# A hybrid decoder trunk on eight cores: the attention branch ahead of the recurrent projection, and its gating between the steps of the LRU scan

## The chip, the cores and the metric

One Trainium2 chip, all 8 cores, each with its own engines: PE (TensorE), ACT (ScalarE), DVE (VectorE), POOL (GpSimd) and SP (SyncE). Every core runs the same program on its own prompt sequence and its own 16 of the 128 sample sequences; the cores exchange nothing. The metric is the device time of the slowest core in microseconds; less is better.

## The reference, cut to what matters

One inference step of a decoder of two layers. A prompt group (8 sequences of 2048 positions) and a sample group (128 sequences of 4 positions, with states and key/value caches from before) go through the same layers, width 1024:

```
h = RMSNorm(x);  [x_r | q | k | v | g_A | g_B] = h @ W_in
branch A: x_r -> causal conv, width 4 -> RG-LRU (gates r, i: 8 blocks of 128 x 128; then a scan over positions)
branch B: attention in a window of 128, 8 query heads on 2 key/value heads, sinks, position bias
m = (sigmoid(g_A) * (A @ W_A) + sigmoid(g_B) * (B @ W_B)) @ W_out
x = x + RMSNorm(m);  then x = x + RMSNorm(ConvFFN(RMSNorm(x)))
```

The LRU computes r and i as sigmoids, a = exp(c r), mult = sqrt(1 - a^2), and scans h_t = a_t h_(t-1) + mult i x_t. The outputs are the two groups' activations and all states: the LRU's, the convolutions', and the caches of the last 128 keys and values.

## The kernel before

A core takes its prompt in four passes of 512 positions (`TP`); in pass 0 its 64 sample positions (`NS`) ride along as 64 more columns. In each pass both layers are run, so there are eight layer-passes (`do_layer`). Activations lie with the 1024 features in eight chunks of 128 partitions and the positions along the free side; a projection of one chunk is a group of eight matmuls, 128 x 512, summed in one of eight PSUM banks, and ACT evacuates it (`proj`, line 499, whose matmul is L506).

The program is a list of operations in one order (`Sched`). Each engine executes its own operations strictly in that order; an operation waits by semaphore for what wrote its inputs and for the readers of what it overwrites, tracked by address in granules of 256 bytes, so that tiles which share addresses wait for one another. PSUM banks are handed out in rotation (`Banks`). So where a line stands in the program decides what it is queued behind on its engine.

Weights come in blocks of 512 columns, 8 KB per partition, through five slots (`WStream`): the block sequence is written out in `layer_block_keys` (line 230), POOL issues the load of block n when block n-5 has been released, and the load itself waits for PE's last read of the slot.

A layer-pass runs in this order up to the FFN:

- RMSNorm, then (lines 662 to 702) x_r: in pass 0 first the states, loaded to `stout` and transposed by PE (L667, L675); then the projection of x_r to `XR` (L693), and a copy of its last columns, `convhist` (L699), on DVE.
- q (L711), k (L725) and v (L739); in pass 0 also the samples' new rows, `kvnew` (L756), which SP stores with 32 small DMAs (L761, L762), followed by two copies in HBM of the rest of the caches (L765, L766).
- The LRU in four steps of two chunks, in double buffers. `convS(g)`: eight DVE operations (L780, L783) and two bf16 copies `xcb` on ACT (L794). `gatesS(g)`: four gate matmuls (L804) and four sigmoids (L806). `expS(g)`: exponentials and logarithms on ACT (L815, L821, L824) and two squares on DVE. `dveS(g)`: per chunk two products and the scan on DVE (L834, L836, L839) and the copy `lro` on ACT (L853). The order is written out in lines 861 to 876: step g's `dveS` stands behind `convS(g+1)` and `gatesS(g+1)`. Sigmoid and exponential lie in different tables, so ACT loads a table twice per step. Behind it, states are transposed and stored (in pass 0 and pass 3).
- Attention: in pass 0 first the caches, through one buffer `cstage` (L890, PE transposes L897, then L903 and a cast to `Vs`, L904). Then `attn_waves` over 32 units (64 in pass 0): score matmul, bias and row minimum on DVE, exponential on ACT, transposes, product with V. The working sets share addresses with the LRU's second buffer, `cstage` with its first.
- Gating (lines 959 to 999): per half of the columns, four weight blocks are taken together; per chunk there are four matmul groups (g_A, lro by W_A, g_B, attn by W_B: L979), two sigmoids (L986, L988), two products and a sum (L990, L992, L994) to `merged`.
- The output projection, and behind it the FFN, which the change does not touch.

Of the kernel before, what the change touches and what calls it, by code (L numbers as in the profile page):

```python
# [229 lines left out]
def layer_block_keys(l):  # L230
    ks = [("win", l, 0), ("win", l, 1), ("win", l, 2), ("win", l, 3), ("win", l, 4)]
    for hf in range(2):
        ks += [("wlo", l, hf), ("win", l, 5 + hf), ("wao", l, hf), ("win", l, 7 + hf)]
# [4 lines left out]
    return ks


def build():
# [413 lines left out]
    def do_layer(p, l, T, subs, has_s, last_pass, XRs):  # L655
        if True:
# [6 lines left out]
            if has_s:
                S.add("sp", lambda e, l=l: e.dma_start(out=stout[0:48, 0:D], in_=st_c[l]), writes=["stout"], dsem="stin")
                for c in range(NCH):
                    b = banks.alloc()
                    S.add("pe", lambda e, b=b, c=c: e.transpose(ps_t[b][:, 0:48], stout[0:48, c * 128:(c + 1) * 128], identf[0:48, 0:48]),  # L667
                          reads=["stout", "identf"], writes=[PSR(b)])
                    S.add("act", lambda e, b=b, c=c: e.copy(out=XRs[:, c, :, 0:3], in_=ps_t[b][:, 0:48].rearrange("p (b k) -> p b k", k=3)),
                          writes=[PSR(b), ("XR", c)])  # L670
                    banks.free(b)
                S.add("sp", lambda e, l=l: e.dma_start(out=stout[0:16, 0:D], in_=st_h[l]), writes=["stout"], dsem="stin")
                for c in range(NCH):
                    b = banks.alloc()
                    S.add("pe", lambda e, b=b, c=c: e.transpose(ps_t[b][:, 0:16], stout[0:16, c * 128:(c + 1) * 128], identf[0:16, 0:16]),  # L675
                          reads=["stout", "identf"], writes=[PSR(b)])
                    S.add("act", lambda e, b=b, c=c: e.copy(out=h0s[:, c, :], in_=ps_t[b][:, 0:16]), writes=[PSR(b), "h0s"])
                    banks.free(b)

            if p == 0:  # L680
                S.add("dve", lambda e: e.memset(XR[:, :, 0:3], 0.0), writes=XRall)
            else:
                S.add("dve", lambda e, l=l: e.tensor_copy(out=XR[:, :, 0:3], in_=convhist[l][:]),
                      reads=[("convhist", l)], writes=XRall)
            for blk in range(2):
                wt, wres = W.get((p, "win", l, blk))
                wv = wt[:].rearrange("p (k n) -> p k n", n=512)
                for cc in range(4):
                    c = blk * 4 + cc

                    def ev(b, c0, n, c=c):
                        if c0 == 0:
                            S.add("act", lambda e: e.copy(out=XR[:, c, 3:3 + TP], in_=ps_t[b][:, 0:TP]), writes=[PSR(b), ("XR", c)])  # L693
                        else:
                            S.add("act", lambda e: e.copy(out=XRs[:, c, :, 3:7], in_=ps_t[b][:, 0:NS].rearrange("p (b t) -> p b t", t=4)),
                                  writes=[PSR(b), ("XR", c)])
                    proj(wv, wres, cc * 128, h, HR, NCH, subs, ev)
                W.release()
            S.add("dve", lambda e, l=l: e.tensor_copy(out=convhist[l][:], in_=XR[:, :, TP:TP + 3]), reads=XRall, writes=[("convhist", l)])  # L699
            if has_s:  # L700
                S.add("dve", lambda e: e.tensor_copy(out=cs_stage[:].rearrange("p c (b k) -> p c b k", k=3), in_=XRs[:, :, :, 4:7]),
                      reads=XRall, writes=["cs_stage"])

# [185 lines left out]
            if has_s:  # L889
                S.add("sp", lambda e, l=l: e.dma_start(out=cstage[:], in_=ck[l].rearrange("b k d -> k b d")), writes=["cstage"], dsem="stin3")  # L890
                for bb in range(NB):
                    b = banks.alloc()

                    def tr(e, b=b, bb=bb):
                        r = None
                        for kv in range(2):
                            r = e.transpose(ps_t[b][:, kv * 128:(kv + 1) * 128], cstage[:, bb, kv * 128:(kv + 1) * 128], identf[:])  # L897
                        return r
                    S.add("pe", tr, reads=["cstage", "identf"], writes=[PSR(b)])
                    S.add("act", lambda e, b=b, bb=bb: e.copy(out=kTs[:, :, bb, 0:128], in_=ps_t[b][:, 0:256].rearrange("p (v k) -> p v k", k=128)),  # L900
                          writes=[PSR(b), "kTs"])
                    banks.free(b)
                S.add("sp", lambda e, l=l: e.dma_start(out=cstage[:], in_=cv[l].rearrange("b k d -> k b d")), writes=["cstage"], dsem="stin3")  # L903
                S.add("dve", lambda e: e.tensor_copy(out=Vs[:], in_=cstage[:]), reads=["cstage"], writes=["Vs"])  # L904
                for kv in range(2):
                    def ev(b, c0, n, kv=kv):
                        S.add("act", lambda e: e.copy(out=kTs[:, kv, :, 128:132], in_=ps_t[b][:, 0:NS].rearrange("p (b t) -> p b t", t=4)),
                              writes=[PSR(b), "kTs"])
                    proj(wkv, wkv_res, kv * 128, h, HR, NCH, [(TP, NS)], ev)
                S.add("pool", lambda e, l=l: e.dma_start(out=Vn4[:], in_=o_sv[l][:, 124:128, :].rearrange("b t d -> t b d")),  # L910
                      reads=[("dram", "osv", l)], writes=["Vn4"], dsem="vn4")
                for kv in range(2):
                    S.add("dve", lambda e, kv=kv: e.tensor_copy(
                        out=qTs[:, kv, :, :].rearrange("p b (g t) -> p b g t", t=4),
                        in_=qT[:, kv * 4:kv * 4 + 4, TP:TP + NS].rearrange("p g (b t) -> p b g t", t=4)),
                        reads=[("qT", kv * 4 + g) for g in range(4)], writes=["qTs"])
            W.release()

            units = []
            for hh in range(8):  # L920
                kv = hh // 4
                grp = {}
                for j in range(4):
                    first_blk = (p == 0 and j == 0)
                    if first_blk:
                        kap = kT[:, kv, 128:256]
                        bias_ap = biasp[:, hh, 128:256]
                        vbl = [(Vt[:, 1, kv * 128:(kv + 1) * 128], 0, 128)]
                        NK = 128
                    else:  # L930
                        kap = kT[:, kv, j * 128:j * 128 + 256]
                        bias_ap = biasp[:, hh, :]
                        vbl = [(Vt[:, j, kv * 128:(kv + 1) * 128], 0, 128), (Vt[:, j + 1, kv * 128:(kv + 1) * 128], 128, 128)]
                        NK = 256

                    def evp(ob, hh=hh):
                        S.add("act", lambda e: e.copy(out=attn[:, hh, 0:TP], in_=ps_t[ob][:, 0:TP]), writes=[PSR(ob), ("attn", hh)])
# [346 lines left out]
```

How the kernel before makes its waits and increments, by code:

```python
        def run(engine, ename):  # L125
            waited = {}
            for op in by_eng[ename]:
                need = {}
                for d in op.deps:
                    p = ops[d]
                    if p.eng == "pe" and ename == "pe" and p.dsem is None:
                        continue
                    sem, val = p.sidx
                    k = id(sem)
                    if waited.get(k, 0) >= val:
                        continue
                    if k not in need or need[k][1] < val:
                        need[k] = (sem, val)
                for k, (sem, val) in need.items():
                    engine.wait_ge(sem, val)
                    waited[k] = val
                r = op.fn(engine)
                insts = r if isinstance(r, (list, tuple)) else [r]
                if op.dsem is not None:
                    assert len(insts) == op.ninst, (len(insts), op.ninst)
                    for i in insts:
                        i.then_inc(op.sidx[0], 16)
                elif op.signals:
                    insts[-1].then_inc(op.sidx[0], 1)
            if ename == "sp":
                for k, (sem, val) in final_waits.items():
                    engine.wait_ge(sem, val)
```

## Time and profile before

| | |
|---|---|
| median of 3 runs (lowest to highest) | 4682.65 us (4681.45 to 4682.89) |
| the profiled execution, and its span | 4682.71 us, 4681.1 us |
| spans of the eight cores | 4654.2 to 4681.1 us |
| mean granted TensorE clock, as a share of 2.4 GHz | 0.776 to 0.779 |
| busy: PE, DVE, ACT, POOL | 2930.1, 2069.2, 2261.0, 802.8 us |
| chain that ended last | PE 42%, DVE 18%, ACT 15%, issue 10%, DMA 9% |

The trace is that of the slowest core, core 5. Busy time is the sum of the durations of an engine's instructions; a share of the span is a mean over stages with different limits. The chain is followed back from the last instruction, at each step to what released it. "issue" is time in which an engine waited for nothing that the profile shows. A row of the timeline has the start, the time until the last of its instructions ended, engine, line and operation, count, and in brackets how long the engine had been idle and what released it.

### The profile page before, as it was taken

What the parts mean: (1) busy time and instruction counts of PE and PEld (TensorE: products, weight loads), DVE (VectorE), ACT (ScalarE), POOL (GpSimd) and SP (SyncE); (2) the same over time, 40 slices, a digit from 0 to 9 for tenths busy, and PEclk for the clock granted to TensorE, in tenths of its full rate; (3) what the DMA queues carried; (4) which work ended last, traced back from release to release, by engine and by line L of the source; (5) the groups of instructions that cost most, each with busy time, mean ns of one, the idle gap of its engine ahead of it and who ended that gap; (6) DMA issues with size and microseconds to landing.
All of it is one profiled execution on the core that took longest, in us unless ns stands there. A gap on an engine that the chain in (4) does not pass through costs nothing.

```text
span 4681.1 us, 57234 instructions; the slowest of 8 cores (4654.2 to 4681.1 us)
## 1 busy us (share of the span) xinstructions
PE 2930.1 (63%) x15302; PEld 1369.2 (29%) x15302; DVE 2069.2 (44%) x3905; ACT 2261.0 (48%) x4567; POOL 802.8 (17%) x2040
## 2 busy tenths in 40 slices
PE   5156666427665637774778637863777457782786
PEld 2033333213332313331333313321333223331333
DVE  1542562443454152734365163825273254716272
ACT  2463453454554263645465272736363364627273
POOL 0010121000122000320033001510142001410041
PEclk9558778657777758886788858986888768885898
DMA  6215335312444424572167504662457305660454
GB/s 125 57 28 93 64 70 101 73 48 37 83 77 76 101 36 75 101 131 45 37 108 128 110 6 90 109 114 40 77 96 134 83 3 106 116 117 13 90 103 87
DMA packets 114468, 373.49 MB, mean 80 GB/s; under 512 B 14232, under 2 KB 29160, under 8 KB 113640
## 3 DMA queue, kind: packets, MB, share of 16 engines
q0 software_dynamic: 90688, 328.31, 39.9%
q1 hardware_dynamic: 23464, 41.53, 3.0%
q8 instruction: 130, 2.13, 0.2%
q14 instruction: 186, 1.52, 0.1%
HBM read 685.83 MB, written 20.35 MB: 151 GB/s over the span
## 4 chain that ended last, share of the span: by engine, by line
PE 42%; DVE 18%; ACT 15%; issue 10%; DMA 9%; POOL 3%; SPq 1%; DVEq 1%; ACTq 0%; POOLq 0%
PE ps L506 26%; PE ps L979 10%; DVE xc L783 3%; DMA wslot<-win_r 3%; ACT Sbuf L549 2%; DVE x L494 2%; ACT Uv L1057 2%; ACT Ug L1057 2%; DVE mbuf L492 2%; DVE h L483 2%; PE ps L575 2%; DVE xc L839 2%; PE ps L606 1%; DMA o_sf<-stout 1%; DVE cvv L1064 1%
## 5 line engine op out<-in xcount | busy, mean ns | idle before, releaser
L506 PE MATMUL ps<-h,wslot 128*128 128x512 bf16 (+1 forms) x5536 | 1232.2, 387 | 181.4 <-DMA wslot<-wup_r 57.8
L506 PEld LDWEIGHTS ps<-h,wslot 128*128 128x128 bf16 x5536 | 539.1, 102 | 873.4 <-issue 313.2
L506 PE MATMUL ps<-A,wslot 128*128 128x512 bf16 (+1 forms) x2560 | 476.3, 350 | 95.5 <-DVE A L1071 95.5
L1064 DVE SCALAR_TENSOR_TENSOR cvv<-Uv,smalls,cvv 128x512 f32<-128x512 f32 x512 | 383.5, 749 | 312.8 <-ACT cvv L1058 284.4
L1064 DVE SCALAR_TENSOR_TENSOR cvg<-Ug,smalls,cvg 128x512 f32<-128x512 f32 x512 | 385.1, 752 | 64.6 <-ACT cvg L1058 34.5
L492 DVE TENSOR_TENSOR mbuf<-mbuf,rstd 128x512 f32<-128x512 f32 (+1 forms) x128 | 89.8, 702 | 676.2 <-ACT rstd L470 676.2
L979 PE MATMUL ps<-h,wslot 128*128 128x512 bf16 (+1 forms) x1280 | 292.8, 377 | 94.3 <-DMA wslot<-win_r 94.3
L506 PEld LDWEIGHTS ps<-A,wslot 128*128 128x128 bf16 x2560 | 219.2, 100 | 352.9 <-issue 123.0
L804 PE MATMUL ps<-xcb,gatesw 128*128 128x512 bf16 (+1 forms) x160 | 61.4, 545 | 372.7 <-ACT xcb L794 372.7
L575 PE MATMUL ps<-identb,Pn 128*128 128x128 bf16 (+1 forms) x624 | 109.2, 263 | 273.9 <-ACT Pn L559 263.6
L1130 ACT ACTIVATE sq<-ps 128x512 bf16<-128x512 f32 x80 | 41.7, 521 | 400.2 <-PE ps L506 400.2
L1061 POOL COPY ffnhist<-Uv 128x2 f32<-128x2 f32 x256 | 115.5, 451 | 679.1 <-ACT Uv L1057 679.1
L1057 ACT COPY Uv<-ps 128x512 f32<-128x512 f32 x256 | 149.0, 582 | 163.8 <-POOL Uv L1053 91.1
L1058 ACT ACTIVATE cvv<-ps,smalls 128x512 f32<-128x512 f32 x256 | 199.5, 779 | 29.7 <-ACT Uv L1057 1.2
L1058 ACT ACTIVATE cvg<-ps,smalls 128x512 f32<-128x512 f32 x256 | 199.5, 779 | 24.7 <-ACT Ug L1057 1.1
L465 PE MATMUL ps<-sq,ones_b 128*128 128x512 bf16 (+1 forms) x320 | 94.2, 426 | 164.3 <-ACT sq L497 149.1
L1057 ACT COPY Ug<-ps 128x512 f32<-128x512 f32 x256 | 149.8, 585 | 89.5 <-POOL Ug L1053 71.1
L211 POOL DMA_DIRECT2D wslot<-win_r x144 | 76.2, 539 | 642.7 <-PE ps L979 331.0
L979 PEld LDWEIGHTS ps<-h,wslot 128*128 128x128 bf16 x1280 | 116.2, 104 | 239.3 <-issue 139.5
L1071 DVE TENSOR_TENSOR A<-cvv,ggb 128x512 bf16<-128x512 f32 x256 | 175.2, 684 | 24.3 <-ACT ggb L1069 24.3
L483 DVE SCALAR_TENSOR_TENSOR h<-x,smalls,rstd 128x512 bf16<-128x512 f32 (+1 forms) x128 | 94.0, 765 | 201.4 <-ACT rstd L470 150.6
L530 POOL COPY Sbuf<-sinks 128x1 f32<-128x1 f32 (+1 forms) x320 | 54.6, 182 | 735.8 <-ACT Pn L559 328.0
(169 smaller groups left out, 4511.8 us busy)
## 6 DMA issues: line engine op xcount, KB each, us to landing
wslot<-wup_r POOLq DMA_DIRECT2D x256, 512.0 KB, 11.6
wslot<-win_r POOLq DMA_DIRECT2D x144, 512.0 KB, 7.7
wslot<-wdn_r POOLq DMA_DIRECT2D x128, 512.0 KB, 8.9
wslot<-wlo_r POOLq DMA_DIRECT2D x32, 512.0 KB, 7.5
wslot<-wao_r POOLq DMA_DIRECT2D x32, 512.0 KB, 9.4
wslot<-wout_r POOLq DMA_DIRECT2D x32, 512.0 KB, 12.9
tok<-xp SPq DMA_DIRECT2D x4, 2048.0 KB, 7.9
yp<-tok SPq DMA_DIRECT2D x4, 2048.0 KB, 6.6
```

The source lines that it names most:

```text
L465: S.add("pe", lambda e, b=b, c0=c0, n=n, c=c: e.matmul(ps_t[b][:, 0:n], ones_b[:], sq[:, c, c0:c0 + n], start=(c == 0), stop=(c == NCH - 1 ...
L483: S.add("dve", lambda e, c=c: e.scalar_tensor_tensor(out=h[:, c, 0:T], in0=x[:, c, 0:T], scalar=smalls[l][:, gcol + c:gcol + c + 1], in1=r ...
L492: S.add(eng, lambda e, c=c: e.tensor_tensor(out=mbuf[:, c, 0:T], in0=mbuf[:, c, 0:T], in1=rstd[:, 0:T], op=ALU.mult), reads=["rstd"], writ ...
L506: r = e.matmul(ps_t[b][:, 0:n], wt[:, k, col:col + 128], rhs[:, k, c0:c0 + n], start=(k == 0), stop=(k == nk - 1))
L575: r = e.transpose(tps[0:nk, vi * 128:vi * 128 + NQ], Pn[si][0:NQ, k0:k0 + nk], identb[0:NQ, 0:NQ])
L783: S.add("dve", lambda e, c=c, cc=cc, k=k, xo=xo, wcol=wcol: e.scalar_tensor_tensor(out=xo[:, cc, 0:TP], in0=XR[:, c, k:k + TP], scalar=wco ...
L979: r = e.matmul(ps_t[bk][:, 0:n], wv_[:, k, col:col + 128], src[:, k, c0:c0 + n], start=(k == 0), stop=(k == NCH - 1))
L1057: S.add("act", lambda e: e.copy(out=Ub[:, 2:2 + TP], in_=ps_t[b][:, 0:TP]), writes=[PSR(b), Ures])
L1058: S.add("act", lambda e: e.activation(out=cvb[:, 0:TP], in_=ps_t[b][:, 0:TP], func=AF.Identity, scale=wsc(2, jj), bias=bsc(jj)), reads=[SM ...
L1061: S.add("pool", lambda e, Ub=Ub, jj=jj: e.tensor_copy(out=ffnhist[l][:, jj, :], in_=Ub[:, TP:TP + 2]), reads=[Ures], writes=[("ffnhist", l)])
L1064: S.add("dve", lambda e, Ub=Ub, cvb=cvb, jj=jj, k=k: e.scalar_tensor_tensor(out=cvb[:, 0:TP], in0=Ub[:, k:k + TP], scalar=wsc(k, jj), in1= ...
L1071: S.add("dve", lambda e: e.tensor_tensor(out=A[:, j, 0:TP], in0=cvv[ci][:, 0:TP], in1=ggb[ci][:, 0:TP], op=ALU.mult), reads=[("cvv", ci), ...
```

## The change

The blocks for q, k, v and the whole of attention, with the cache loads of pass 0, are moved ahead of the state loads and the projection of x_r; the block sequence of the weights is changed to match. The half of the gating that needs attention's output (g_B and W_B) is cut out of the loop at the end and becomes `b_unit(oc)`, one per chunk of 128 output columns: eight g_B matmuls, eight W_B matmuls, a sigmoid on ACT, a product on DVE that writes `merged`. Two such units stand behind each `gatesS(g)`. The loop at the end keeps the g_A half and adds its product to `merged`. The sigmoid's buffer `sgB2` lies at other addresses than `sgB` did.

```diff
 def layer_block_keys(l):
-    ks = [("win", l, 0), ("win", l, 1), ("win", l, 2), ("win", l, 3), ("win", l, 4)]
-    for hf in range(2):
-        ks += [("wlo", l, hf), ("win", l, 5 + hf), ("wao", l, hf), ("win", l, 7 + hf)]
+    ks = [("win", l, 2), ("win", l, 3), ("win", l, 4), ("win", l, 0), ("win", l, 1)]
+    ks += [("wao", l, 0), ("win", l, 7), ("wao", l, 1), ("win", l, 8)]
+    ks += [("wlo", l, 0), ("win", l, 5), ("wlo", l, 1), ("win", l, 6)]
...
+    sgB2 = [mk("sgB2_%d" % i, [128, TP], F32, RA + 32768 + i * 2048, key=("sgB2", i)) for i in range(2)]
...
             rmsnorm_to_h(l, SM_NMP, T, subs, squares_done=(l > 0))
 
-            XRall = keys("XR", NCH)
...
             for blk in (2, 3):
...
+            if has_s:
+                S.add("sp", lambda e, l=l: e.dma_start(out=cstage[:], in_=ck[l].rearrange("b k d -> k b d")), writes=["cstage"], dsem="stin3")
...
+            W.release()
...
+            attn_waves(units)
+
+            XRall = keys("XR", NCH)
+            if has_s:
+                S.add("sp", lambda e, l=l: e.dma_start(out=stout[0:48, 0:D], in_=st_c[l]), writes=["stout"], dsem="stin")
...
+            for blk in range(2):
+                wt, wres = W.get((p, "win", l, blk))
...
+            S.add("dve", lambda e, l=l: e.tensor_copy(out=convhist[l][:], in_=XR[:, :, TP:TP + 3]), reads=XRall, writes=[("convhist", l)])
...
+            def b_unit(oc):
+                hf, cc = oc // 4, oc % 4
+                if bst["hf"] != hf:
+                    if bst["hf"] >= 0:
+                        W.release()
+                        W.release()
+                    bst["wao"] = W.get((p, "wao", l, hf))
+                    bst["wgB"] = W.get((p, "win", l, 7 + hf))
+                    bst["hf"] = hf
...
+                for (c0, n) in subs:
...
+                    S.add("pe", mkmm(bgB, v_gB, h, cc * 128, c0, n), reads=[wgB_res] + HR, writes=[PSR(bgB)])
+                    S.add("pe", mkmm(bB, v_ao, attn, cc * 128, c0, n), reads=[wao_res] + AR, writes=[PSR(bB)])
+                    S.add("act", lambda e, gi=gi, bgB=bgB, n=n: e.activation(out=sgB2[gi][:, 0:n], in_=ps_t[bgB][:, 0:n], func=AF.Sigmoid),
+                          writes=[PSR(bgB), ("sgB2", gi)])
+                    S.add("dve", lambda e, gi=gi, bB=bB, oc=oc, c0=c0, n=n: e.tensor_tensor(out=merged[:, oc, c0:c0 + n], in0=sgB2[gi][:, 0:n], in1=ps_t[bB][:, 0:n], op=ALU.mult),
+                          reads=[("sgB2", gi)], writes=[PSR(bB), ("merged", oc)])
...
             convS(0)
             gatesS(0)
+            b_unit(0)
+            b_unit(1)
             convS(1)
             expS(0)
             gatesS(1)
+            b_unit(2)
+            b_unit(3)
             dveS(0)
             convS(2)
             expS(1)
             gatesS(2)
+            b_unit(4)
+            b_unit(5)
             dveS(1)
             convS(3)
             expS(2)
             gatesS(3)
+            b_unit(6)
+            b_unit(7)
             dveS(2)
             expS(3)
             dveS(3)
+            W.release()
+            W.release()
...
             for hf in range(2):
                 wlo_t, wlo_res = W.get((p, "wlo", l, hf))
                 wgA_t, wgA_res = W.get((p, "win", l, 5 + hf))
-                wao_t, wao_res = W.get((p, "wao", l, hf))
-                wgB_t, wgB_res = W.get((p, "win", l, 7 + hf))
...
-                        S.add("dve", lambda e, gi=gi, oc=oc, c0=c0, n=n: e.tensor_tensor(out=merged[:, oc, c0:c0 + n], in0=t1b[gi][:, 0:n], in1=sgB[gi][:, 0:n], op=ALU.add),
-                              reads=[("t1b", gi), ("sgB", gi)], writes=[("merged", oc)])
...
+                        S.add("dve", lambda e, gi=gi, oc=oc, c0=c0, n=n: e.tensor_tensor(out=merged[:, oc, c0:c0 + n], in0=t1b[gi][:, 0:n], in1=merged[:, oc, c0:c0 + n], op=ALU.add),
+                              reads=[("t1b", gi)], writes=[("merged", oc)])
```

## Rows read from the trace of the kernel before

**Rows 1.** Busy time by stretch, six layer-passes to the output projection: from:to length, engines.

```profile
2119.50:2347.40 227.90, 133.02 (x609) 58.52 (x610) 92.81 (x193) 108.85 (x239) 18.53 (x57) 0.71 0.25 44
...
sum 1370.10, PE 802.06 PEld 351.97 DVE 557.89 ACT 653.79 POOL 109.83; mean PE 133.68 PEld 58.66 DVE 92.98 ACT 108.97 POOL 18.31
```

**Rows 2.** The same view, pass 1 layer 1: projections, LRU, attention, gating.

```profile
core 5: us, PE busy (x) PEld busy (x) DVE busy (x) ACT busy (x) POOL busy (x), PEclk, DMA share, GB/s
2119.50:2156.30 36.80, 36.04 (x176) 17.40 (x176) 0.79 (x5) 12.14 (x22) 4.39 (x9) 0.96 0.65 111
2156.30:2224.40 68.10, 9.80 (x24) 2.73 (x24) 48.46 (x69) 43.89 (x64) 1.09 (x3) 0.53 0.10 18
2224.40:2272.20 47.80, 25.10 (x152) 11.94 (x153) 27.02 (x96) 41.40 (x135) 5.29 (x31) 0.50 0.00 1
2272.20:2347.40 75.20, 62.08 (x259) 26.46 (x258) 16.54 (x24) 11.42 (x18) 7.76 (x15) 0.89 0.33 62
```

**Rows 3.** Chain of waits, inside the gating: start, length, what.

```profile
2302.91 15.72 DMA wslot<-win_r
```

**Rows 4.** Timeline of PE, the projections of pass 1 layer 1.

```profile
2119.50 32.55 PE L506 MATMUL ps<-h,wslot 128*128 128x512 bf16 x144 [8.02 <-DVE XR L683]
```

**Rows 5.** Timeline of PE: gating's start, a later group, the output projection's start.

```profile
2272.24 3.62 PE L979 MATMUL ps<-h,wslot 128*128 128x512 bf16 x8
...
2277.45 1.89 PE L979 MATMUL ps<-h,wslot 128*128 128x512 bf16 x8
...
2347.37 2.97 PE L506 MATMUL ps<-merged,wslot 128*128 128x512 bf16 x13 [1.91 <-DVE merged L994]
```

**Rows 6.** Timeline of the LRU, pass 1 layer 1: conv starts, gates, products.

```profile
2162.42 0.54 DVE L780 TENSOR_SCALAR xc<-XR,smalls 128x512 f32<-128x512 f32 x1
...
2163.35 1.86 PE L804 MATMUL ps<-xcb,gatesw 128*128 128x512 bf16 x4 [7.81 <-ACT xcb L794]
...
2179.27 0.55 DVE L780 TENSOR_SCALAR xc<-XR,smalls 128x512 f32<-128x512 f32 x1
...
2190.97 0.69 DVE L836 TENSOR_TENSOR ii<-ii,rr 128x512 f32<-128x512 f32 x1 [0.81 <-ACT rr L824]
...
2194.93 0.63 ACT L853 CAST lro<-xc 128x512 bf16<-128x512 f32 x1
...
2196.62 0.55 DVE L780 TENSOR_SCALAR xc<-XR,smalls 128x512 f32<-128x512 f32 x1 [0.46 <-ACT lro L853]
```

**Rows 7.** Instructions by line: g_B's sigmoid, its product; busy, mean ns.

```profile
L992 DVE TENSOR_TENSOR sgB<-sgB,ps 128x512 f32<-128x512 f32 x80 | 47.4, 593 | 232.0 <-PE ps L979 232.0
...
L988 ACT ACTIVATE sgB<-ps 128x512 f32<-128x512 f32 x80 | 41.8, 523 | 231.3 <-PE ps L979 230.1 <-DVE sgB L992 0.8
```

**Rows 8.** Busy time by stretch, pass 0: both layers, then layer 0's stages.

```profile
73.40:435.90 362.50, 186.05 (x1288) 99.11 (x1289) 131.78 (x393) 165.73 (x487) 26.01 (x93) 0.68 0.28 55
835.50:1189.10 353.60, 185.03 (x1288) 98.29 (x1289) 132.06 (x393) 165.09 (x486) 25.49 (x92) 0.68 0.25 56
...
114.70:206.90 92.20, 9.54 (x38) 3.77 (x37) 64.28 (x145) 50.01 (x81) 0.66 (x1) 0.52 0.26 50
206.90:258.40 51.50, 12.29 (x72) 9.77 (x70) 2.62 (x4) 8.70 (x22) 2.07 (x10) 0.60 0.41 108
258.40:338.80 80.40, 45.26 (x297) 25.41 (x298) 43.08 (x193) 70.02 (x297) 9.87 (x56) 0.50 0.01 1
```

**Rows 9.** SP's queue in pass 0 layer 0; landing times of L766, L890, L903.

```profile
116.53 0.32 SPq L761 DMA_DIRECT2D o_sk<-kvnew  x1
...
129.40 0.58 SPq L766 DMA_DIRECT2D o_sv<-cv  x1
...
221.47 0.41 SPq L890 DMA_DIRECT2D cstage<-ck  x1
...
DMA to landing us min/median/max: 14.9/19.3/23.8
...
DMA to landing us min/median/max: 8.3/9.3/10.4
...
DMA to landing us min/median/max: 13.1/15.0/16.8
```

**Rows 10.** DMA issues: weight blocks of W_in, size of one, median us to landing.

```profile
wslot<-win_r POOLq DMA_DIRECT2D x144, 512.0 KB, 7.7
```

More of the change, by code:

```diff
@@ L660, in do_layer @@
             rmsnorm_to_h(l, SM_NMP, T, subs, squares_done=(l > 0))
-            XRall = keys("XR", NCH)
[L663 to L702, printed above, removed]
             for blk in (2, 3):
@@ new lines, in do_layer, with evp @@
+            W.release()
+            units = []
+            for hh in range(8):
+                kv = hh // 4
+                grp = {}
+                for j in range(4):
+                    first_blk = (p == 0 and j == 0)
+                    if first_blk:
+                        kap = kT[:, kv, 128:256]
+                        bias_ap = biasp[:, hh, 128:256]
+                        vbl = [(Vt[:, 1, kv * 128:(kv + 1) * 128], 0, 128)]
+                        NK = 128
+                    else:
+                        kap = kT[:, kv, j * 128:j * 128 + 256]
+                        bias_ap = biasp[:, hh, :]
+                        vbl = [(Vt[:, j, kv * 128:(kv + 1) * 128], 0, 128), (Vt[:, j + 1, kv * 128:(kv + 1) * 128], 128, 128)]
+                        NK = 256
+                    def evp(ob, hh=hh):
+                        S.add("act", lambda e: e.copy(out=attn[:, hh, 0:TP], in_=ps_t[ob][:, 0:TP]), writes=[PSR(ob), ("attn", hh)])
+                    units.append(dict(qap=qT[:, hh, j * 128:(j + 1) * 128], kap=kap, NQ=128, NK=NK, bias_ap=bias_ap, bias_key="biasp",
+                                      sink_ap=sinks[l][:, hh:hh + 1], vblocks=vbl, rd=[("qT", hh), "kT", "Vt", ("sinks", l)],
+                                      grp=grp, out_c0=j * 128, last=(j == 3), evac=evp))
@@ new lines, in do_layer, with evs @@
+            if has_s:
+                for kv in range(2):
+                    grp = {}
+                    for bb in range(NB):
+                        vbl = [(Vs[:, bb, kv * 128:(kv + 1) * 128], 0, 128), (Vn4[0:4, bb, kv * 128:(kv + 1) * 128], 128, 4)]
+                        def evs(ob, kv=kv):
+                            S.add("act", lambda e: e.copy(
+                                out=attn[:, kv * 4:kv * 4 + 4, TP:TP + NS].rearrange("p g (b t) -> p b g t", t=4),
+                                in_=ps_t[ob][:, 0:256].rearrange("p (b g t) -> p b g t", g=4, t=4)),
+                                writes=[PSR(ob)] + [("attn", kv * 4 + g) for g in range(4)])
+                        units.append(dict(qap=qTs[:, kv, bb, :], kap=kTs[:, kv, bb, :], NQ=16, NK=132, bias_ap=biass[:, kv, :], bias_key="biass",
+                                          sink_ap=sinks[l][0:16, 8 + kv:9 + kv], vblocks=vbl, rd=["qTs", "kTs", "Vs", "Vn4", ("sinks", l)],
+                                          grp=grp, out_c0=bb * 16, last=(bb == NB - 1), evac=evs))
@@ new lines, in do_layer, with ev @@
+            if p == 0:
+                S.add("dve", lambda e: e.memset(XR[:, :, 0:3], 0.0), writes=XRall)
+            else:
+                S.add("dve", lambda e, l=l: e.tensor_copy(out=XR[:, :, 0:3], in_=convhist[l][:]),
+                      reads=[("convhist", l)], writes=XRall)
+            for blk in range(2):
+                wt, wres = W.get((p, "win", l, blk))
+                wv = wt[:].rearrange("p (k n) -> p k n", n=512)
+                for cc in range(4):
+                    c = blk * 4 + cc
+                    def ev(b, c0, n, c=c):
+                        if c0 == 0:
+                            S.add("act", lambda e: e.copy(out=XR[:, c, 3:3 + TP], in_=ps_t[b][:, 0:TP]), writes=[PSR(b), ("XR", c)])
+                        else:
+                            S.add("act", lambda e: e.copy(out=XRs[:, c, :, 3:7], in_=ps_t[b][:, 0:NS].rearrange("p (b t) -> p b t", t=4)),
+                                  writes=[PSR(b), ("XR", c)])
+                    proj(wv, wres, cc * 128, h, HR, NCH, subs, ev)
+                W.release()
@@ new lines, in do_layer, with mkmm, mm @@
+            S.add("dve", lambda e, l=l: e.tensor_copy(out=convhist[l][:], in_=XR[:, :, TP:TP + 3]), reads=XRall, writes=[("convhist", l)])
+            if has_s:
+                S.add("dve", lambda e: e.tensor_copy(out=cs_stage[:].rearrange("p c (b k) -> p c b k", k=3), in_=XRs[:, :, :, 4:7]),
+                      reads=XRall, writes=["cs_stage"])
+            AR = keys("attn", 8)
+            LR = keys("lro", NCH)
+            def mkmm(bk, wv_, src, col, c0, n):
+                def mm(e):
+                    r = None
+                    for k in range(NCH):
+                        r = e.matmul(ps_t[bk][:, 0:n], wv_[:, k, col:col + 128], src[:, k, c0:c0 + n], start=(k == 0), stop=(k == NCH - 1))
+                    return r
+                return mm
@@ L876, in do_layer @@
             dveS(3)
+            W.release()
+            W.release()
             if has_s:
@@ L887, in do_layer @@
                 transpose_out(lambda k: pst[:, 0:24], [24], [o_plc[l].rearrange("k (c p) -> (k c) p", p=128)], ["pst"], "plc")
[L889 to L937, printed above, removed]
-                    units.append(dict(qap=qT[:, hh, j * 128:(j + 1) * 128], kap=kap, NQ=128, NK=NK, bias_ap=bias_ap, bias_key="biasp",
-                                      sink_ap=sinks[l][:, hh:hh + 1], vblocks=vbl, rd=[("qT", hh), "kT", "Vt", ("sinks", l)],
-                                      grp=grp, out_c0=j * 128, last=(j == 3), evac=evp))
@@ L955, in do_layer @@
-            attn_waves(units)
-            LR = keys("lro", NCH)
-            AR = keys("attn", 8)
             for hf in range(2):
@@ L982, in do_layer @@
[L982 to L985 removed]
+                        bA, bgA = banks.alloc(), banks.alloc()
+                        S.add("pe", mkmm(bgA, v_gA, h, cc * 128, c0, n), reads=[wgA_res] + HR, writes=[PSR(bgA)])
@@ L986, in do_layer @@
+                        S.add("pe", mkmm(bA, v_lo, lro, cc * 128, c0, n), reads=[wlo_res] + LR, writes=[PSR(bA)])
                         S.add("act", lambda e, gi=gi, bgA=bgA, n=n: e.activation(out=sgA[gi][:, 0:n], in_=ps_t[bgA][:, 0:n], func=AF.Sigmoid),
                               writes=[PSR(bgA), ("sgA", gi)])
-                        S.add("act", lambda e, gi=gi, bgB=bgB, n=n: e.activation(out=sgB[gi][:, 0:n], in_=ps_t[bgB][:, 0:n], func=AF.Sigmoid),
-                              writes=[PSR(bgB), ("sgB", gi)])
@@ L1000, in do_layer @@
+                W.release()
+                W.release()
             MR = keys("merged", NCH)
```

84 lines of the change are left out of this document (51 added, 33 removed).

## The prediction

> **What bounds the kernel now.** A profiled execution took 4682.71 us, its span is 4681.1 us, and the median of the runs shown is 4682.65 us; the three agree to 0.04%, so a saving in the span is taken over one to one. No measurement of this kernel can tell less than about 0.2% (9.4 us) from no change. I read first the busy time by stretch, from a layer's first projection matmul to its first output-projection matmul, since nothing in the FFN behind it is edited. In passes 1 to 3 the six such stretches come to 1370.1 us [rows 1], 228.35 each. Inside one of them [rows 2] the limit changes four times: PE is full while it projects (36.0 of 36.8 us); in the LRU stage, 68.1 us, it has 9.8 us of work while ACT and DVE hand a chain to and fro; in attention, 47.8 us, ACT is nearly full (41.4); in the gating PE has 62.1 of 75.2. The granted clock follows: 0.96, 0.53, 0.50, 0.89. Next the chain of waits: inside the gating stands a DMA wait of 15.72 us for the second half's weights [rows 3], because one half holds four of the five slots; each of the eight layer-passes has one. So two things are to be had: PE's idle LRU stage, and this wait.
>
> **The prices of a matmul.** The 144 projections took 32.55 us [rows 4], V's 32 the rest of PE's 36.0. Eight matmuls 512 wide cost 3.62 us when the gating begins, 0.43 each (1.2 GHz), and 1.89 a little later (2.4 GHz) [rows 5]; with eight slow ones the 144 leave 0.215 for each of the rest.
>
> **Passes 1 to 3, step by step** (pass 1, layer 1, now 227.9 us). Q, K and V now come without XR: 36.0 less 64 x 0.215 = 22.2. From V's end to attention's first DVE operation I put 2 us (V's evacuation, a weight issue on POOL and the sink copy that is queued behind it); at least the 0.8 us that now lie between V's end and conv0 (36.8 less 36.0 [rows 2]), at most some 3. Attention itself is unchanged: 47.8. XR's 64 matmuls now stand alone behind it, starting slow: 8 x 0.43 + 56 x 0.215 = 15.5, and 1.2 for the last evacuation and the convhist copy ahead of conv0. Then the LRU, 68.1 + x. Gating A: its first g_A group runs early, as it needs only h; the other 120 matmuls wait for lro and cost 8 x 0.43 + 112 x 0.215 = 27.5, with 0.3 of hand-over, and the 1.9 us of products ahead of the output projection stay [rows 5]. Sum 22.2 + 2 + 47.8 + 15.5 + 1.2 + 68.1 + 27.8 + 1.9 + x = 186.5 + x.
>
> The term x is the heart. The B units are not put beside the LRU, they are put **into its in-order queues**. On DVE the products of units 0 and 1 stand ahead of conv1, on ACT their sigmoids stand ahead of the xcb copies of conv1, and the exponentials of step 0 wait behind those. First step: gate matmuls end 8.9 us after conv0's start [rows 2, 6]; two units are 32 matmuls, about six of them still slow (6 x 0.43 + 26 x 0.215 = 8.2), then a product and a hand-over, 0.8 (the product 0.59 busy [rows 7]): conv1 starts at 17.9, where it started at 6.1 [rows 6], so +11.8. Later steps: from a conv's start (2179.27) ACT is through its gate sigmoids 15.7 us later (2194.93) [rows 6]; two more sigmoids (0.52 [rows 7]) make 16.8, by which time PE's pair ends too (gates at 8.9, plus 8.2); the product 0.7; then dveS, now at full pace because its exponentials are long done: from the second product (2190.97) to the next conv is 5.65, less a wait of 0.46, plus the first product 0.7, gives 5.9; 0.4 of hand-overs. That is 23.8 against 17.35 now (2179.27 to 2196.62), +6.4, three times. x = 11.8 + 19.2 = 31. Bounds: 27 if PE is at speed at once and every hand-over shrinks, 35 if twelve matmuls of each pair are slow. Each layer: 217.5. Pass 3 writes its states ahead of attention now and ahead of gating A then, where ACT is equally held; I keep 2.5 us for each of its two layers. Six layers: 6 x 217.5 + 5 = 1310 against 1370.1, **-60** (-84 to -36).
>
> The DMA wait goes: wao and g_B of half 0 are in slots before the LRU, half 1's weights follow behind K/V and XR, those of gating A when b_unit(4) releases a pair. What is late next is lro.
>
> **Pass 0** has a price of its own. It moves the cache loads, with their SP queue, ahead of the LRU. Layer 0 takes 362.5 us now and layer 1 353.6 [rows 8]. SP issues the 32 new-row stores and two HBM copies from 116.5 to 130.0 [rows 9], hidden beside the LRU today; the cstage load is issued at 221.47 and attention starts at 258.4, a chain of 36.9 us (load, transposes, second load, cast). In layer 1 it is 5.8 shorter by the landing times [rows 9]. After: new rows ready at 43.1 - 15.7 (XR's share) = 27.4, issues until 40.9. Will the load wait behind the copies? No row shows a load behind them. Between 0 and (23.8 - 0.6 =) 23.2 us in layer 0, 14.3 in layer 1; I take the upper end, because the second copy, issued 0.7 us after the first on the same queue, lands last of all. The Trainium skill, DMA: Bandwidth & Descriptors, Queues, rings and completion order, has it that on each DMA engine descriptors are consumed in ring order, which speaks against this change: by it the load stands behind both copies; without it pass 0 would be 37 us shorter. No run here shows which holds for this load.
>
> The samples' V rows, which POOL reads back from HBM, move along; they follow the stores and are covered by the longer load chain: nothing.
>
> Layer 0: 40.9 + 23.2 + 36.9 = 101; attention 80.4 [rows 8]; the state loads and their 16 transposes, now in PE's queue between attention and XR, 5 (no row shows them in the path; the four output groups with their stores take 51.5 - 36.9 = 14.6 [rows 8, 9], so two input groups lie between 0 and 7.3); XR 17.6 and 1.5; LRU 92.2 + 35 (the 64-column samples lengthen each step: 13.4 + 3 x 7.2); the output transposes some 4 of those 14.6, ahead of gating A in PE's queue; gating A 128 wide and 128 narrow matmuls, 36.7; products 1.9. Sum 375.3, +13. Their store chain, part of the 51.5 us between LRU and attention now [rows 8], still holds ACT some 12 us, but PE's spare banks cover it; uncovered it would add up to 8. Layer 1 by the same steps: 360.6, +7. Pass 0: **+20** (-17 to +36).
>
> Total -60 + 20 = -40: **4643 us**. The case's own range is 4580 to 4695: both ends of the copies, and either x or pass 0 at its far end.
>
> **Rivals.** (1) *The units are truly hidden*: the step cost is only their engine time, 8 sigmoids and 8 products, x about 9. For: PE is idle 58 us of the LRU. Against: program order on DVE and ACT, as above. 22 us less in eight layers: 4467 us.
>
> (2) *The slower side: PE stays at 1.2 GHz through the units.* Each pair follows idling like the 7.81 us ahead of the gate matmuls, which are slow (four in 1.86 us [rows 6]); the LRU's granted clock is 0.53 [rows 2]. A pair then costs 32 x 0.43 = 13.7: first step +17.3, later ones 8.9 + 13.7 + 0.8 = 23.4 up to dveS where it was 17.5, +5.9: x = 54. Six layers 23 more each, pass 0 some 26 more each: 4643 + 190 = 4833 us. It decides from x = 36 on, where the total meets today's. Against: after 8.02 us of idling the projections still average 0.226 [rows 4], so all but some eight are fast, and a pair is 32 in a row behind four gate matmuls.
>
> (3) *The weight wait does not go*, because the g_B pair of half 1 lands late (its load can start only when XR's first slot is read): about 15 us for eight layers, 4763 us. Against: it is needed some 40 us after its issue, and such loads land in 7.7 (median) [rows 10].
>
> **Chances.** The forecast case 0.70 (faster 0.58, same 0.08, slower 0.04), rival 1 0.07, rival 2 0.14, rival 3 0.07, the rest 0.02 on no change. So faster by over 0.2% 0.65, same 0.10, slower 0.25. The range, 4575 to 4725, leaves out rivals 1, most of 2 and 3, and takes in both ends of x and of the copies.
>
> **What would show it.** In the changed profile: no DMA wait in the gating; conv1 starting about 18 us after conv0 with DVE idle between them, held by the B products; steps of 24 us; an LRU of 99 us; gating A near 28; in pass 0 the first cstage load landing 30 us after its issue. Steps of 17 to 20 us, or a load landing in 10, would make it faster; pairs of 14 us on PE would make it slower.

## The result: 1.2% slower, all of it lost in pass 0

The changed kernel takes 4753.4 us (median), the kernel before 4682.8; their ratio is 1.0118, 95% interval 1.0091 to 1.0145. I had forecast 4643 us, faster, with a range of 4575 to 4725: the sign was wrong. Runs in which one die ran at a lower clock (up to 4976 us) pull the plain medians up and are left out of every ratio and of the table below; without them the changed kernel takes 4725 to 4769 us. The profiled execution of after has a span of 4737.2 us on its slowest core, 4.

The trace shows where the time goes. First passes 1 to 3, by the same stretches as [rows 1]: busy time by stretch of core 4.

```profile
core 4: us, PE busy (x) PEld busy (x) DVE busy (x) ACT busy (x) POOL busy (x), PEclk, DMA share, GB/s
...
2216.92:2438.45 221.53, 133.85 (x599) 59.24 (x607) 92.50 (x192) 108.43 (x239) 18.35 (x57) 0.74 0.29 53
...
sum 1322.00, PE 793.34 PEld 353.71 DVE 556.70 ACT 651.72 POOL 109.96; mean PE 132.22 PEld 58.95 DVE 92.78 ACT 108.62 POOL 18.33
```

1322.0 us against 1370.1 (core 5, the slowest of before): 48 gained, where I had forecast 60. The same view of pass 1, layer 1, for the LRU and for gating A, answers to [rows 2]:

```profile
2306.60:2407.40 100.80, 39.77 (x149) 16.19 (x152) 53.99 (x77) 48.42 (x72) 5.05 (x10) 0.73 0.28 52
2407.40:2438.45 31.05, 28.79 (x118) 12.39 (x121) 11.04 (x16) 6.06 (x9) 3.43 (x7) 0.90 0.40 69
```

PE's work in the LRU rose from 9.8 to 39.8 us and the granted clock from 0.53 to 0.73, but the stage grew from 68.1 to 100.8. Why, DVE's timeline of this LRU tells (beside [rows 6]):

```profile
2306.69 0.54 DVE L886 TENSOR_SCALAR xc<-XR,smalls 128x512 f32<-128x512 f32 x1
...
2320.37 0.69 DVE L869 TENSOR_TENSOR merged<-sgB,ps 128x512 bf16<-128x512 f32 x1 [7.54 <-PE ps L844]
2323.82 0.69 DVE L869 TENSOR_TENSOR merged<-sgB,ps 128x512 bf16<-128x512 f32 x1 [2.77 <-PE ps L844]
2324.43 0.54 DVE L886 TENSOR_SCALAR xc<-XR,smalls 128x512 f32<-128x512 f32 x1
...
2333.45 1.31 DVE L924 TENSOR_TENSOR rr<-aa 128x512 f32<-128x512 f32 x2 [2.90 <-ACT aa L921]
2340.85 0.69 DVE L869 TENSOR_TENSOR merged<-sgB,ps 128x512 bf16<-128x512 f32 x1 [6.09 <-ACT sgB L867]
...
2348.47 0.55 DVE L886 TENSOR_SCALAR xc<-XR,smalls 128x512 f32<-128x512 f32 x1 [0.18 <-DVE hstate L961]
```

conv1 starts 17.74 us after conv0 and conv2 24.04 after conv1; each time DVE has stood idle ahead of a B product (7.54 and 2.77 us, then 6.09).

Then pass 0. Its end is the first store of yp; each row gives the first and the last of four, core 5 (the slowest core of before), before and after:

```profile
L1153 SPq DMA_DIRECT2D yp<-tok x4: 372/380/400, 1583.0 to 4674.0; - x4
```

```profile
L1181 SPq DMA_DIRECT2D yp<-tok x4: 372/383/400, 1679.3 to 4718.8; - x4
```

Pass 0 ends 96.3 us later, passes 1 to 3 take 51.5 less: +44.8, which is also the difference of the two spans of core 5 (4725.9 and 4681.1). On core 4 pass 0 ends 118 later. Cores differ in this: of the cores 4 and 5, the one that ends pass 0 later in one trace is the earlier one in the other. In the mean of the eight cores pass 0 ends 99.5 us later (82 to 118) and passes 1 to 3 take 43.6 less. Where in pass 0: core 5, busy time by stretch, layers 0 and 1 from the first projection to the first output projection, then layer 0 up to attention, up to conv0, the LRU, and gating A (beside [rows 8]).

```profile
72.33:473.02 400.69, 189.09 (x1240) 99.02 (x1241) 132.26 (x394) 162.64 (x488) 24.64 (x90) 0.66 0.28 52
887.99:1278.31 390.32, 188.40 (x1241) 99.00 (x1242) 132.27 (x394) 162.43 (x488) 24.52 (x90) 0.66 0.25 53
72.33:173.91 101.58, 35.47 (x240) 20.84 (x240) 3.35 (x8) 16.19 (x41) 4.86 (x15) 0.68 0.58 116
173.91:277.74 103.83, 64.71 (x440) 35.98 (x440) 43.69 (x197) 79.67 (x330) 11.67 (x60) 0.58 0.07 12
277.74:429.50 151.76, 51.32 (x290) 22.85 (x291) 71.38 (x161) 56.72 (x96) 4.62 (x9) 0.64 0.20 35
429.50:473.02 43.52, 37.59 (x272) 19.35 (x270) 13.83 (x32) 10.05 (x21) 3.48 (x7) 0.88 0.33 56
```

Up to conv0 it took 205.4 us (forecast 205.5), behind the LRU 43.5 (forecast 42.6). The LRU took 151.8; I had 127.2. PE's timeline of one step shows a wait that I had not seen:

```profile
312.90 2.08 PE L910 MATMUL ps<-xcb,gatesw 128*128 128x512 bf16 x8 [11.16 <-ACT xcb L900]
320.91 3.57 PE L844 MATMUL ps<-h,wslot 128*128 128x512 bf16 x8 [5.93 <-ACT ii L912]
```

The unit's first matmul waits for the gate **sigmoids**, though it reads nothing of theirs. In pass 0 a step's gates take 2 chunks x 2 column groups x 2 gates = 8 PSUM banks, all there are, so the unit gets the bank of a gate that ACT has yet to read. (Run e4 below gives them other banks.)

### The profile page after: what moved, and what is told of

Its sections match the earlier page's. It is cut to its first block, busy times and chain, and to the rows that moved or that the text cites. A ratio compares the mean times of both kernels' runs of the same rounds, so it can differ in the third digit from the quotient of the medians.

```text
span 4737.2 us, 56840 instructions; the slowest of 8 cores (4710.9 to 4737.2 us)
## 1 busy us (share of the span) xinstructions
PE 2896.5 (61%) x15056; PEld 1367.3 (29%) x15302; DVE 2070.2 (44%) x3905; ACT 2259.0 (48%) x4567; POOL 805.9 (17%) x2040
## 4 chain that ended last, share of the span: by engine, by line
PE 40%; DVE 19%; ACT 16%; issue 11%; DMA 8%; POOL 4%; SPq 1%; DVEq 1%; ACTq 1%; POOLq 0%
PE ps L507 23%; PE ps L844 9%; DVE xc L889 3%; ACT Sbuf L550 2%; ACT Uv L1085 2%; DMA o_sf<-stout 2%; ACT Ug L1085 2%; DVE x L495 2%; DVE mbuf L493 2%; DVE h L484 2%; DVE xc L945 2%; PE ps L576 1%; PE ps L607 1%; DMA cstage<-ck 1%; POOL wslot L211 1%
## 5 line engine op out<-in xcount | busy, mean ns | idle before, releaser
L507 PE MATMUL ps<-h,wslot 128*128 128x512 bf16 (+1 forms) x5412 | 1212.5, 384 | 216.4 <-DVE h L484 57.3
L844 PE MATMUL ps<-h,wslot 128*128 128x512 bf16 (+1 forms) x1270 | 295.6, 382 | 48.0 <-ACT ii L912 31.2
L507 PEld LDWEIGHTS ps<-A,wslot 128*128 128x128 bf16 x2560 | 218.6, 99 | 361.3 <-issue 129.9
L1099 DVE TENSOR_TENSOR A<-cvv,ggb 128x512 bf16<-128x512 f32 x256 | 175.2, 684 | 24.6 <-ACT ggb L1097 24.6
L550 ACT ACTIVATE Sbuf<-Sbuf,stat 128x257 f32<-128x257 f32 (+2 forms) x320 | 150.5, 474 | 56.0 <-DVE stat L542 56.0
```

The costliest lines, as they stand in the source:

```text
L507: r = e.matmul(ps_t[b][:, 0:n], wt[:, k, col:col + 128], rhs[:, k, c0:c0 + n], start=(k == 0), stop=(k == nk - 1))
L550: S.add("act", lambda e, si=si, NQ=NQ, NK=NK: e.activation(out=Sbuf[si][0:NQ, 0:1 + NK], in_=Sbuf[si][0:NQ, 0:1 + NK], func=AF.Exp, bias=s ...
L844: r = e.matmul(ps_t[bk][:, 0:n], wv_[:, k, col:col + 128], src[:, k, c0:c0 + n], start=(k == 0), stop=(k == NCH - 1))
L1099: S.add("dve", lambda e: e.tensor_tensor(out=A[:, j, 0:TP], in0=cvv[ci][:, 0:TP], in1=ggb[ci][:, 0:TP], op=ALU.mult), reads=[("cvv", ci), ...
```

## Experiments

Each ratio is to the kernel before on the same chip. "First store" and "last store" are those of yp on core 0 (its profile); the kernel before has 1569.8 and 4652.8 there, the changed one 1665.2 and 4703.8. In all ten traces one core of each pair (0 and 1, 2 and 3, and so on) ends pass 0 later than the other, by 9 to 21 us; core 0 is the earlier one of its pair in all of them but e5 and e8. Of the edits below, the first is cut from the code; the others are told in short, partly in words.

| run | first store | last less first | times, us | ratio to before, 95% |
|---|---|---|---|---|
| before | 1569.8 | 3083.0 | 4676 to 4734 | |
| after | 1665.2 | 3038.6 | 4725 to 4769 | 1.0118 (1.0091 to 1.0145) |
| e1, pass 0 old | 1569.0 | 3046.7 | 4638 to 4654 | 0.9892 (0.9785 to 1.0000) |
| e2, products late | 1569.5 | 2889.3 | 4485, 4485 | 0.9545 (0.9444 to 0.9647) |
| e3, copies late | 1620.1 | 3039.3 | 4695 to 4724 | 1.0020 (0.9973 to 1.0067) |
| e4, banks | 1625.3 | 3042.0 | 4687 to 4750 | 1.0029 (0.9975 to 1.0084) |
| e5, units behind | 1592.5 | 2954.3 | 4552 to 4555 | 0.9719 (0.9696 to 0.9741) |
| e6, wait only | 1532.6 | 2994.9 | 4554 to 4557 | 0.9725 (0.9708 to 0.9743) |
| e7, all mended | 1510.1 | 2893.0 | 4433 to 4437 | 0.9467 (0.9450 to 0.9485) |
| e8, first step | 1518.0 | 2884.7 | 4413, 4414 | none given |

**Pass 0 undone.** do_layer and the weight order of before serve pass 0:

```
-            for key in layer_block_keys(l):
+            for key in (layer_block_keys_0(l) if p == 0 else layer_block_keys(l)):
...
-            do_layer(p, l, T, subs, has_s, last_pass, XRs)
+            (do_layer_0 if p == 0 else do_layer)(p, l, T, subs, has_s, last_pass, XRs)
```

> Pass 0 in the old order (old gating, old weight order), passes 1 to 3 in the new. Theory: the whole loss of the change sits in pass 0 (its end 96 us later on the same core), and the other three passes are 17.4, 14.0 and 20.1 us shorter, as their output stores show (-51.5). So 4683 - 51 = 4632 us, between 4620 and 4645, and the end of pass 0 where it was before (1570 to 1586 us). Rival: the shorter passes are only the other side of a late pass 0 (cores out of step, so less fighting for HBM); then the gain goes with it, 4665 to 4690.

The first store is back at 1569.0, and the three runs are 4638, 4642 and 4654 us, nearer to the theory's 4632 than to the rival's band. The interval of the ratio alone reaches 1.0; with the trace it is clear: the loss sits in pass 0. Passes 1 to 3 gave 36 us here on core 0, where the changed kernel gave 44 (38 and 43.6 in the mean of the eight cores; the 51.5 that the theory went by is the largest of the eight). So the rival can own 6 to 8 us of the gain, not more.

**Products late.** On top of e1, in passes 1 to 3, units on banks 4 to 7, gates on 0 to 3, and the product moved:

```
 def expS(g):  # behind the square rr <- aa*aa
+    b_prods()          # the products of the units issued one step before
...
 def b_unit(oc):
-    S.add("dve", ... merged = sgB2 * ps ...)
+    prods.append((gi, bB, oc, c0, n))
```

> As the run with the old pass 0, and in passes 1 to 3 the products of a step's two B units leave their place ahead of the LRU's own DVE work: they come one step later, behind the square of the decay, where DVE waits for ACT's Ln and Exp in any case. Matmuls, sigmoids and products are the same in number. Theory (the LRU got longer by DVE's program order alone): conv1 starts 6 to 7 us after conv0 instead of 17.8, steps fall from 23.9 to 17.5 to 19 us, x from 32 to under 8 us, which is 24 to 30 us in each of six layer-passes: about 4632 - 160 = 4470 us (4450 to 4490). Rival (PE and ACT are the limit: 36 matmuls a step, some at 1.2 GHz, and two more sigmoids): steps stay above 22 us, 4600 to 4635.

DVE's timeline of the second step of pass 1, layer 1, core 0:

```profile
2187.02 0.55 DVE L901 TENSOR_SCALAR xc<-XR,smalls 128x512 f32<-128x512 f32 x1 [0.18 <-DVE hstate L976]
...
2196.00 1.30 DVE L938 TENSOR_TENSOR rr<-aa 128x512 f32<-128x512 f32 x2 [2.84 <-ACT aa L935]
2197.22 0.68 DVE L864 TENSOR_TENSOR merged<-sgB,ps 128x512 bf16<-128x512 f32 x1
...
2204.76 0.55 DVE L901 TENSOR_SCALAR xc<-XR,smalls 128x512 f32<-128x512 f32 x1
```

The 6.09 us of idling ahead of the product are gone and the step takes 17.74 us. The fixed banks are no rival here: in the changed kernel's LRU above no unit waits for a bank. The same stage, busy time by stretch, LRU and gating A:

```profile
2159.29:2233.90 74.61, 41.33 (x152) 16.13 (x152) 53.53 (x77) 47.98 (x73) 4.97 (x10) 0.82 0.37 68
2233.90:2263.78 29.88, 27.75 (x120) 12.11 (x121) 11.04 (x16) 6.05 (x9) 3.43 (x7) 0.94 0.42 79
```

PE does as much in it as in e1 (41.3 us; 40.5), so x, now 74.6 - 67.9 = 6.7 (67.9 is the LRU without units, run e5 below), was program order and not engine time. Fastest run against e1's fastest, 153 us are saved with the same number of matmuls, sigmoids and products; 160 were expected.

**Copies behind the loads**, and **shared banks**, each alone on the changed kernel, in pass 0:

```
-  o_sk <- ck ; o_sv <- cv ; cstage <- ck ; ... cstage <- cv
+  cstage <- ck ; ... cstage <- cv ; o_sk <- ck ; o_sv <- cv
```

> The changed kernel, with only the two HBM copies of the caches in pass 0 moved behind the second cache load on SP's queue; the 32 small stores stay ahead of the first load. Theory (the load waits in the order of its queue for the copies): it lands some 10 us after its issue instead of 35.6 and 29.2, the stretches of layer 0 and 1 lose about 23 and 14 us, less what the second load now meets: pass 0 25 to 37 us shorter, 4753 - 31 = about 4720. Rival (the load is slow because all cores read and write the caches at the same time, whatever the order): landing stays above 25 us, 4745 to 4755.

```
-  gates, per chunk and column group: b = banks.alloc()             (8 banks a step)
+  512 columns: banks 0 to 3; the four 64-column groups: bank 4     (5 banks a step)
-  units, per column group: bgB, bB = banks.alloc(), banks.alloc()
+  512 columns: 5, 6 and 7, 0; the four 64-column groups: bank 1
```

> The changed kernel, with other PSUM banks in pass 0's LRU alone: the gates' four 64-column groups share one bank, the two units' four share another, so that the g_B groups no longer stand behind the banks of the same step's gates. The columns, sigmoids and products are as many as before. Theory (bank order): PE's waits for the gate sigmoids (31 us in all) shrink to under 8, a step of pass 0 falls from 37 us to 29 to 33, so 4 to 8 us in seven or eight steps: pass 0 25 to 60 us shorter, 4695 to 4730. Rival (the extra is DVE's program order, with products that stand ahead of the next conv until ACT has done the gate sigmoids, and the samples' small operations): PE waits less, but steps stay above 34 us and the time above 4738.

Copies first. DMA issues of cstage, time to landing (min, median, max), changed kernel and e3, both core 5:

```profile
DMA to landing us min/median/max: 27.7/31.6/35.6
```

```profile
DMA to landing us min/median/max: 10.4/10.7/11.1
```

These are the first loads of the two layers: three times as fast with the same bytes moved, only in another order, and pass 0 ends 45.1 us sooner on core 0 (25 to 37 expected). In layer 0 of the changed kernel the two copies and the load are issued within 1.4 us, and land one behind the other, 14.3, 27.1 and 35.6 us after their issue: the load comes some 9 us behind the second copy, about what it takes alone. The best time is 4695, 30 below the changed kernel's best. By the Trainium skill, DMA: Bandwidth & Descriptors, Queues, rings and completion order, descriptors of a ring are consumed in order. The two runs agree with it: in layer 0 the load takes 35.6 us behind the copies, 11.1 ahead of them.

Banks. PE's waits at the units' line in layer 0's LRU, core 5, were 19.3 us on the gate sigmoids in the changed kernel; in e4 none are listed. Busy time by stretch, e4's two LRUs of pass 0:

```profile
279.37:412.20 132.83, 44.20 (x290) 20.98 (x291) 71.39 (x161) 56.87 (x96) 4.62 (x9) 0.66 0.22 40
1056.94:1188.70 131.76, 43.78 (x290) 21.08 (x291) 71.34 (x161) 56.92 (x96) 4.56 (x9) 0.67 0.21 40
```

151.8 us became 132.8, with DVE's and ACT's work the same (71.4 and 56.9): the 19 us match the 19.3 us of waits that PE no longer has. The edit also puts the 64-column groups behind the wide ones; what that does by itself was not tried. The first store comes 39.9 us sooner, the best time is 39 below the changed kernel's best.

**No interleaving**, on e1; and, on the kernel before, **the wait alone**:

```
-  gates, b_unit(0), b_unit(1), conv1, ...
+  the LRU as it was; then for oc in range(8): b_unit(oc); then gating A
```

> As the run with the old pass 0, but in passes 1 to 3 all eight B units stand behind the LRU, ahead of gating A: the order of the branches and of the weights is the changed kernel's, only the interleaving is gone. Theory (interleaved in program order the units cost the LRU x = 32 us and hide 27.5 us of matmuls, 128 at 0.215, so they gain nothing, and the change's gain in passes 1 to 3 is the weight wait alone): LRU 68 us instead of 100, gating 27 longer, 4595 to 4645, against 4637 with the interleaving. Rival (the interleaving hides the units and the 32 us have another cause, such as XR's new place): 6 x 27.5 us more, about 4800.

```
-  per half: wlo, g_A, wao, g_B loaded; 16 groups; four slots released
+  per half: wao, g_B loaded; B groups; two released; wlo, g_A loaded; A groups; two released
```

> The kernel before, with all four passes in the old order of branches; only the gating is cut in four: B half 0, A half 0, B half 1, A half 1, with the weights streamed in that order and two slots released at a time instead of four. Theory (the 15.7 us wait in each of eight layer-passes is there because one half of the gating holds four of five slots): the wait goes, 8 x 15.7 = 126 less, 4683 - 126 = about 4557 (4550 to 4590), more than the whole reordering brings. Rival (the wait is a matter of HBM or of POOL's issue order, and comes back at the output projection's or the FFN's weights): 4640 to 4685.

e5 is faster than either expectation. Without interleaving the passes 1 to 3 are 92 us **shorter** (3046.7 to 2954.3). Busy time by stretch in pass 1, layer 1, the LRU and then what is left of the gating, e1 first and e5 behind it, both core 0:

```profile
2185.70:2286.10 100.40, 40.45 (x152) 16.30 (x152) 53.92 (x77) 48.43 (x73) 5.02 (x10) 0.73 0.28 53
2286.10:2315.63 29.53, 27.39 (x120) 12.01 (x121) 11.04 (x16) 6.06 (x9) 3.42 (x7) 0.95 0.38 72
```

```profile
2193.10:2261.00 67.90, 22.55 (x80) 8.36 (x80) 48.39 (x69) 43.84 (x64) 2.85 (x6) 0.65 0.13 20
2261.00:2309.18 48.18, 44.09 (x192) 19.35 (x193) 16.44 (x24) 10.74 (x18) 5.55 (x11) 0.93 0.72 125
```

The sum is 116.1, against 129.9 in e1. I had put 27.5 us of units behind the LRU; only 18.7 came (48.2 less 29.5), because PE runs ahead in its own queue: behind the last gates it does four units on eight free banks while ACT and DVE finish the LRU undisturbed.

```profile
2241.70 3.21 PE L855 MATMUL ps<-h,wslot 128*128 128x512 bf16 x8
...
2255.10 1.89 PE L855 MATMUL ps<-attn,wslot 128*128 128x512 bf16 x8
2263.18 3.57 PE L855 MATMUL ps<-h,wslot 128*128 128x512 bf16 x8 [6.19 <-ACT sgB L878]
```

So the interleaving as the change wrote it costs 13.8 us a layer-pass against none, and with late products (104.5 in e2) it gains 11.6. Six times these are 83 and 70 us; the fastest runs of e1, e5 and e2 are 86 and 67 us apart. The Trainium skill, Perfetto Trace Analysis, Optimization Strategy, says that a kernel whose busiest engine changes over time may gain from interleaving such stretches. The runs show both signs with the same work interleaved.

e6 met its number: the eight waits in the chain of before (19.9 to 13.7 us, [rows 3] is one of them) add up to 127 us, and the runs are 126 to 129 below 4683. The reordering is not needed to remove that wait; in passes 1 to 3 six of the waits make 88.8 us, and the change gained 48 there.

**All mended.** The new order in all passes, with e2's products, e4's banks, e3's copies and the first cache load ahead of the 32 stores:

> The changed order in all four passes, mended where the runs so far point: units' products one step later in all passes; in pass 0 the shared banks for the 64-column groups, the first cache load ahead of the 32 new-row stores and the two HBM copies behind the second load. Theory (pass 0's loss is a sum of terms that add up): pass 0 of the changed kernel is 95 us longer than before on core 0; less 45 for the copies (measured), some 26 for the stores that are now behind the load, 40 for the banks (measured), 2 x 30 for the products: 76 us below the old pass 0, so 4485 - 76 = about 4410 (4390 to 4445). Rival (pass 0 stays worse in the new order, because the cache chain and the sample work sit in the path whatever is done): above 4475.

4433 to 4437, inside the expected band: pass 0 ends 60 us sooner than in the kernel before (76 expected), and its layer-0 LRU, 151.8 us in the changed kernel, takes 110.2 (busy time by stretch, core 5):

```profile
246.39:356.60 110.21, 45.91 (x290) 20.85 (x291) 70.97 (x161) 56.82 (x96) 4.62 (x9) 0.70 0.26 48
```

This version is faster than the kernel before by 5.3% (5.15 to 5.5), than the changed one by 293 us and than e6 by 121, fastest run against fastest.

**First step.** Units from step 1 on, the last four behind step 3:

```
-  gates0, units 0 1, conv1, exp0, gates1, units 2 3, ...
+  gates0, conv1, exp0, gates1, units 0 1, ... gates3, units 4 5 6 7
```

> As the run with everything mended, with the units one step later in all passes: none in the first step, units 0 and 1 behind the gates of step 1, 2 and 3 of step 2, 4 to 7 behind those of step 3, the last two on banks that the gates have left. Theory (what is left of x is the first step: the sigmoids of units 0 and 1 stand on ACT ahead of the xcb copy of conv1 and wait for PE, so that conv2 starts 21.7 us after conv1 and not 17): conv2 comes 4 to 5 us sooner, and the LRU's tail takes two more units in PE's idle time; 8 layer-passes, 4432 - 36 = about 4396 (4385 to 4415). Rival (the tail has no room for the second pair, so gating A starts as much later as the first step gains): 4425 to 4445.

4413 and 4414 us, at the upper end of the theory's band and below the rival's: 20 us less than e7's fastest, of the 36 that the theory summed up. Core 0 does not show it: its last store is at 4402.7, where e7 has 4403.1, because it is the earlier core of its pair in e7 and the later one in e8. In the mean of the eight cores pass 0 ends 10.1 us sooner and passes 1 to 3 take 8.3 less. conv2 comes 18.4 us after conv1 instead of 21.9 (pass 1, layer 0), but the next steps give most of it back: the six layer-passes keep 1.4 us each.

## Why the prediction was wrong

- **The step that failed: x in pass 0.** "LRU 92.2 + 35 (the 64-column samples lengthen each step: 13.4 + 3 x 7.2)" counted engine time and left out the banks: in pass 0 a step has none to spare. Measured 151.8 - 92.2 = 59.6 in layer 0. With other banks the same LRU took 132.8 (e4), so 19 of the missing 24.6 are the banks' wait; what the other 5.6 are was not taken apart. Two layers: 47 us (24.6 and 22.6). The 35 itself stood on no row of pass 0.
- **The end of a stretch, misread.** The stretches of [rows 8] end at 435.90 and 1189.10, which I took for the first output projection. They are its second half, held by its weights; the first half began at 426.61:

```profile
426.61 8.00 PE L506 MATMUL ps<-merged,wslot 128*128 128x512 bf16 x64 [1.57 <-DVE merged L994]
435.90 1.45 PE L506 MATMUL ps<-merged,wslot 128*128 128x512 bf16 x6 [1.30 <-DMA wslot<-wout_r]
```

  So the kernel before was 9.3 and 8.7 us better than the sum that I compared with: 18 us.
- **Small ones.** In layer 1 the first load landed after 27.7 us, 5 later than forecast. From layer 0's output projection to layer 1's first projection, code that nobody edited, it took 415.0 us instead of 408.9 on core 5 (core 0: 407.0 and 406.0; core 4: 421.5 and 407.0). On core 5 ACT waits there 67.6 us in all for the stores of the FFN's states, where it waited 58.0 before; why they take longer was not tried. 20 + 47 + 18 + 5 + 6 = 96, which is what pass 0 lost on core 5; terms of 1 to 3 us either way are left out and cancel.
- **The chain of the cache loads: right.** The load landed 35.6 us after its issue, attention began after 101.6 us (101), conv0 after 205.4 (205.5). The upper end that I took for the copies was the true one; in e3 the copies moved away made pass 0 45 us shorter, where I had 37.
- **Passes 1 to 3: right in mechanism and nearly in size.** conv1 at 17.7 (forecast 17.9), steps 24.0 (23.8), x 32.7 (31), gating A 31.1 with its products (29.7); no wait for weights in the gating. Six layers gave 48 of the forecast 60.
- **Rivals.** PE did not stay slow: groups of eight at 1.89 us, granted clock 0.73. The weight wait did not stay. "Truly hidden" (x about 9) is not what the change does, but e2 shows that 6.7 can be had with the same work.
- **The chances.** I gave pass 0 a range of -17 to +36 that holds the copies and a store chain but no bound for its LRU, which rested on steps of passes 1 to 3 stretched by a guess. The eight banks that decided stand in the description of the kernel; the prediction speaks of PE's spare banks and counts them nowhere. Nor does its own range of 4580 to 4695 come out of its terms: both far ends together give 4582 to 4683.

## What to carry to other kernels

Work that is interleaved in program order is hidden only if its operands are ready when the in-order engine reaches it; put the consumer where that engine waits anyway, and count the buffers (here PSUM banks) that one step needs in every variant of the loop, the one with extra columns above all. Before a branch is moved to hide a wait for weights, release the slots more finely: that alone was worth 2.7% here, and the move as it was written minus 1.2%. Loads that start a chain go ahead of bulk copies on the same queue.
